# Hybrid encoder trunk, one core: the key products of the RWKV blocks are made by POOL in place of DVE

## The chip, the cores and the metric

The kernel runs on one core of one Trainium2 chip, in one launch. The metric is the device time of that launch in microseconds. Five engines share the work: PE (TensorE), DVE (VectorE), ACT (ScalarE), POOL (GpSimd) and SP (SyncE, which here only issues transfers). Each has its own instruction queue that it runs in order; they meet at semaphores.

## What is computed

An encoder of two layers on x (512 tokens of 1024 features, float32). A layer has a token mixer in two halves of 512 features: latent attention with four heads, and a bidirectional RWKV-7 group with eight heads of 64. A gated MLP with a width-3 convolution follows. The part that matters here, cut from the reference:

```python
kk = heads(k * k_k).astype(jnp.float32)
kk = kk * lax.rsqrt(jnp.sum(kk * kk, axis=-1, keepdims=True) + 1e-12)

def direction(xw, xa, d, reverse):
    w = rwkv_decay(xw, w0[d], w2[d])
    a = jax.nn.sigmoid(a0[d] + xa @ a2[d])
    k_d = k * (1 + (a - 1) * k_a)
    y = wkv7_scan(heads(r), heads(w), heads(k_d), heads(v), kk, heads(a), reverse)
    return y, k_d

y_f, k_f = direction(xw_f, xa_f, 0, False)
y_b, k_b = direction(xw_b, xa_b, 1, True)
...
k_bonus = 0.5 * (k_f + k_b)
bonus = jnp.sum(heads(r * k_bonus) * r_k, axis=-1, keepdims=True) * heads(v)
```

The kernel computes the scan in chunks of 64 tokens. For that, the key of each direction, `k_d`, is also divided by the running product of the decays up to its token. The key and the divided key are the two products that this change moves: the first is k times a factor, the second is the first times the inverse decay product.

## The kernel before

The 512 RWKV features are four blocks (RB = 4) of 128 features, that is of two heads; a tile is 128 features by 512 tokens. Each layer runs through these stages: norm; projections (19 tiles of weights, each split into a high and a low part of less mantissa, the high part by ACT, the low part by POOL in `rest_tile`); attention in two passes (`hp` 0 and 1); four RWKV rounds, one per block; the output projection (8 more tiles); and the MLP, whose weights ACT splits again and POOL (`rest_mlp`, first half) and DVE (second half) subtract.

The order on each engine is written out by hand. A round (`rwkv_round`) walks the scan of one block over its eight chunks (steps s = 0 to 7) on PE, with ACT and DVE taking each result out of PSUM. Between the steps DVE inverts the triangular matrices of the next block, and at the end of the round it prepares the block after that. This last part is the function `edge(l, nxt, early)`. It is called once after the attention and once after each of the first three rounds; in three of these four calls per layer a block is left to be prepared (`early` is true). In the texts below "edge 0" is the call after the attention, "edge 1" and "edge 2" the calls after the first and second round; they prepare blocks 1, 2 and 3. Block 0 is prepared during the last projections (b = 2 and 3 of the DVE loop).

For each direction d (0 forward, 1 backward) the preparation of a block is, with the lines of the profile:

- ACT: growth and inverse growth of the decays (L1081, L1086), the rate (L1076), and the key's factor f into the tile LW (`factor`, L1091). At edges 1 and 2 these come after the last step of the round; at edge 0 they are made during the second attention pass.
- DVE: `queries` (L1567 to L1573, four instructions), `removals` (L1579 and L1582; the second gives the product b), then `keys` (L1587: LW times k in place; L1589: that times the inverse decay product, into the second half of the tile BK), and `bonus` (L1593, L1595).

On DVE one edge is: queries and removals of d = 0, two diagonal copies (L1706), queries and removals of d = 1, `scan_ring` for chunk 1 of the block that comes next in the scan (L1711; it takes the chunk's products, called G1 below, out of PSUM), keys of both directions, bonus. The next round's first step (L1717, then L1711 for chunk 2) and the inversion's first instruction (L1622) follow.

On PE the same stretch is `level_rest` and the start of the round: the products of chunk 1 (L617), L576, then `rwkv_triangle` of d = 0 (L541, which needs b of d = 0), L587, the first solve (L674), the products of chunk 2 (L617, which need the bank that G1 is taken out of), the update (L684), and `rwkv_triangle` of d = 1. ACT copies the triangles out (L1105), and L1622 waits for these copies. The second half of BK is read by PE only a round later. The bonus is summed by PE at step 3 of the next round.

Names: `pre_v` is the semaphore of DVE's preparation, `pre_a` that of ACT's, `sc_p` that of the scan on PE ("Y" is its last step), `att_p` that of the attention on PE ("pv1" is its last product).

Of the kernel before, what the change touches and what calls it, by code (L numbers as in the profile page):

```python
# [39 lines left out]
RB = RW // P  # L40
# [58 lines left out]
def trunk(nc, x, c, pos, cst, prm, tiles, mlp, ada, mlaw, lora, out):  # L99
    ctx = ExitStack()  # L100
    with ctx:
# [199 lines left out]
        for i in range(10):  # L301
# [11 lines left out]
            if i in (7, 9):  # L313
# [9 lines left out]
        vr_a = steps("vr_a", ["vr"])  # L323
        pre_v = steps("pre_v", ["cw0", "cw1"] + [f"{n}{d}" for d in D2 for n in ("z", "zf", "r", "em", "bb", "b")]
                      + [f"{n}{d}" for d in D2 for n in ("kd", "k")])
        bon_v, bon_p = steps("bon_v", ["kbs", "kbr", "bon"]), steps("bon_p", ["BON"])
# [177 lines left out]
        def _(pe):  # L504
# [100 lines left out]
            def scan_gram(it, s):  # L605

                p = it % 2
                if s:
                    pe.wait_ge(sc_v.sem, sc_v.at(f"G{s - 1}", it))
                else:  # L610
                    pe.wait_ge(sc_v.sem, sc_v.before(f"G{NCH - 1}", it))
                    pe.wait_ge(pre_v.sem, pre_v.at("k1", it))
                for d in D2:
                    for h in range(2):
                        for e in range(2):
                            rows, half = slice(64 * e, 64 * e + 64), slice(64 * h, 64 * h + 64)
                            last = mm(PS[3 + e][half, d * P:(d + 1) * P], BK[p][d][rows, s, h, :], ZR[p][d][rows, s, :, :].rearrange("p a t -> p (a t)"),  # L617
                                      start=True, stop=True)
                own(sc_p, last, f"G{s}")
# [376 lines left out]
        def _(act):  # L996
# [260 lines left out]
            def out_norm_square(l, i):  # L1257

                if i >= 2:
                    act.wait_ge(pre_v.sem, pre_v.at("k1", l * RB + 1))  # L1260
                act.wait_ge(att_v.sem, att_v.at("o1", l * 2 + 1))
# [213 lines left out]
        def _(dve):  # L1475
# [81 lines left out]
            def decay_sum(it, d):  # L1557

                dve.wait_ge(ear_a.sem, ear_a.at(f"l{d}", it))
                own(pre_v, dve.tensor_tensor_scan(CW[d], scan_mask, LW[d], 0.0, ALU.mult, ALU.add), f"cw{d}")  # L1560

# [21 lines left out]

            def keys(it, b, d):

                dve.wait_ge(pre_a.sem, pre_a.at(f"f{d}", it))
                own(pre_v, TTT(KDD[d], LW[d], facing(mix(K0 + b), d), ALU.mult), f"kd{d}")  # L1587
                dve.wait_ge(pre_v.sem, pre_v.at(f"kd{d}", it))
                own(pre_v, TTT(BK[it % 2][d][:, :, 1, :], chunks(KDD[d]), chunks(PI[d]), ALU.mult), f"k{d}")  # L1589

            def bonus(it, b):

                own(bon_v, TTT(KDD[0], KDD[0], KDD[1][:, ::-1], ALU.add), "kbs")  # L1593
                dve.wait_ge(bon_v.sem, bon_v.at("kbs", it))
# [193 lines left out]
            def edge(l, nxt, early):  # L1788
# [11 lines left out]
                if early:  # L1800
                    for d in D2:
                        keys(new + 1, nxt + 1, d)
                    bonus(new + 1, nxt + 1)
# [33 lines left out]
            for l in range(DEPTH):  # L1837
# [58 lines left out]
                for b in range(RB):  # L1896
# [17 lines left out]
                    if b == 3:  # L1914
                        queries(first, 0, 1)
                        removals(first, 0, 1)
                        for d in D2:
                            keys(first, 0, d)
                        bonus(first, 0)
# [148 lines left out]
        def _(pool):  # L2068
            credit(pool, [spl_q, msp_q])

# [6 lines left out]
            def rest_mlp(n, q):  # L2077
# [3 lines left out]
                    msp_q.sem, msp_q.one("l0"))  # L2081

            for l in range(DEPTH):
                with pool.Fori(0, (NPROJ + 2) // 3) as i:
                    for t in range(3):
                        rest_tile(t, l * NTILE + i * 3 + t)

                pool.wait_ge(att_p.sem, att_p.at("pv1", l * 2 + 1))
                settle(pool, "pool")
                for t in range(NPROJ + 2, NTILE):  # L2090
                    rest_tile(t, l * NTILE + t)
# [97 lines left out]
```

## Time and profile before

| | us |
|---|---|
| median of 3 runs | 1761.25 |
| the three runs | 1763.83, 1757.83, 1761.25 |
| the profiled execution | 1759.34 |
| its span | 1757.4 |
| PE busy | 1594.0 (91%) |
| DVE busy | 1010.3 (57%) |
| ACT busy | 741.6 (42%) |
| POOL busy | 291.7 (17%) |

All times of the trace are counted from the start of the span. Engine rows read: line, engine, operation, tiles written and read, shapes, count. Layer 0 spans about 0 to 875 us and its edges lie near 275 to 286, 318 to 329 and 366 to 378; in layer 1 they lie near 1129 to 1140, 1171 to 1182 and 1220 to 1231. Between the projections and the output projection POOL has no work.

### The profile page before, as it was taken

The page shows a single profiled execution, that of the slowest core. Times are in us where ns is not written, and L with a number is a line of the kernel's source. Part 1 is how long each engine was busy: PE and PEld are TensorE (multiplying, and loading weights), DVE is VectorE, ACT ScalarE, POOL GpSimd, SP SyncE.
Part 4 walks back from the last instruction along what each step waited for, and adds up shares of the span by engine and source line. Part 5 has one row for each costly group of instructions (what it writes and reads, how often), then busy time and mean ns, then how long its engine had stood idle before and what let it go on. Part 6 is the DMA issues. An engine that isn't in the chain of part 4 may idle for free.

```text
span 1757.4 us, 29139 instructions
## 1 busy us (share of the span) xinstructions
PE 1594.0 (91%) x11824; PEld 1178.3 (67%) x11824; DVE 1010.3 (57%) x1517; ACT 741.6 (42%) x1217; POOL 291.7 (17%) x124
## 2 busy tenths in 40 slices
PE   2899878988989999989979998898899999999997
PEld 0677436666768888877757753465666788887885
DVE  6676776886257777644343356688651644444333
ACT  3455444776442223322334454476563323333222
POOL 1232000001212222212213410000013122222220
PEclk8899998999999999999989999889999999999999
DMA  7353121000325555533404200100004222222221
GB/s 312 108 189 120 63 97 38 3 3 2 112 85 202 186 186 186 188 128 113 146 1 153 84 28 1 37 3 3 2 1 144 72 95 95 92 90 82 96 95 72
DMA packets 34657, 163.06 MB, mean 93 GB/s; under 512 B 3840, under 2 KB 4096, under 8 KB 25856
## 3 DMA queue, kind: packets, MB, share of 16 engines
q1 hardware_dynamic: 34560, 161.65, 26.3%
q8 instruction: 75, 1.23, 0.3%
q14 instruction: 22, 0.18, 0.0%
HBM read 159.54 MB, written 2.10 MB: 92 GB/s over the span
## 4 chain that ended last, share of the span: by engine, by line
PE 54%; issue 30%; DVE 6%; ACT 5%; POOL 4%; DMA 0%; POOLq 0%; DVEq 0%; ACTq 0%
PE bank L511 8%; PE bank L513 8%; PE bank L512 8%; PE bank_pair L511 3%; PE bank_pair L513 3%; PE bank_pair L512 3%; POOL work_parts L2080 2%; PE bank_pair L913 2%; PE bank_pair L617 2%; POOL proj_weights_parts L2075 2%; PE bank L674 1%; PE bank L855 1%; PE bank L655 1%; PE bank L640 1%; PE bank L684 1%
## 5 line engine op out<-in xcount | busy, mean ns | idle before, releaser
L511 PE MATMUL bank<-work_parts,y_mix_parts 128*128 128x512 f32 x792 | 316.0, 399 | 22.3 <-DVE work_parts L1816 10.3
L1829 DVE TENSOR_TENSOR work_parts<-work,y_mix_parts 128x1024 fp32r<-128x1024 f32 x66 | 169.7, 2572 | 255.7 <-ACT y_mix_parts L1021 255.7
L513 PE MATMUL bank<-work_parts 128*128 128x512 f32 x792 | 315.7, 399 | 0.0
L2075 POOL TENSOR_TENSOR proj_weights_parts<-proj_weights,proj_weights_hi_parts 128x1024 fp32r<-128x1024 f32 x54 | 132.4, 2458 | 822.4 <-ACT proj_weights_hi_parts L1017 743.3
L2080 POOL TENSOR_TENSOR work_parts<-work,y_mix_parts 128x1024 fp32r<-128x1024 f32 x66 | 159.1, 2411 | 611.0 <-ACT y_mix_parts L1021 611.0
L1021 ACT ACTIVATE y_mix_parts<-work 128x1024 fp32r<-128x1024 f32 x132 | 133.0, 1054 | 262.3 <-DMA work<-mlp_dram 252.6
L512 PE MATMUL bank<-work_parts,y_mix_parts 128*128 128x512 f32 x528 | 208.9, 396 | 0.0
L511 PEld LDWEIGHTS bank<-work_parts,y_mix_parts 128*128 128x128 f32 x792 | 150.9, 191 | 60.2 <-issue 25.6
L513 PEld LDWEIGHTS bank<-work_parts 128*128 128x128 f32 x792 | 150.5, 190 | 35.8
L511 PE MATMUL bank<-work_parts,proj_weights_hi_parts 128*128 128x512 f32 x272 | 112.4, 413 | 25.7 <-DVE work_parts L1816 23.4
L512 PEld LDWEIGHTS bank<-work_parts,y_mix_parts 128*128 128x128 f32 x528 | 100.0, 189 | 24.1
L513 PE MATMUL bank<-work_parts,proj_weights_parts 128*128 128x512 f32 x272 | 108.7, 400 | 0.0
L513 PE MATMUL bank_pair<-work_parts 128*128 128x512 f32 x264 | 105.0, 398 | 0.0
L512 PE MATMUL bank<-mixer_inputs_parts,y_mix_parts 128*128 (+1 forms) x264 | 104.6, 396 | 0.0
L511 PE MATMUL bank_pair<-work_parts,y_mix_parts 128*128 128x512 f32 x264 | 104.6, 396 | 0.0
L1449 ACT ACTIVATE work<-work 128x512 f32<-128x512 f32 x44 | 27.8, 633 | 156.1 <-DVE work L2015 156.1
L1492 DVE CUSTOM_DVE_ANT_0 work<-work,c_act 128x1024 f32<-128x1024 f32 x64 | 75.7, 1219 | 14.1 <-DMA work<-ada_dram 14.0
L512 PE MATMUL bank<-work_parts,proj_weights_hi_parts 128*128 128x512 f32 x208 | 83.7, 402 | 0.0
L511 PEld LDWEIGHTS bank<-work_parts,proj_weights_hi_parts 128*128 128x128 f32 x272 | 52.3, 192 | 43.2 <-issue 27.9
L511 PE MATMUL bank_pair<-work_parts,proj_weights_hi_parts 128*128 128x512 f32 x160 | 71.1, 444 | 4.9 <-POOL proj_weights_parts L2075 4.9
L512 PE MATMUL bank_pair<-work_parts,y_mix_parts 128*128 128x512 f32 x176 | 69.1, 393 | 0.0
L771 PE MATMUL bank<-squares,constants 128*128 128x512 f32 x80 | 44.9, 690 | 21.6 <-ACT squares L1034 21.6
(292 smaller groups left out, 2976.1 us busy)
## 6 DMA issues: line engine op xcount, KB each, us to landing
work<-mlp_dram SPq DMA_DIRECT2D x66, 1024.0 KB, 4.9
work<-ada_dram SPq DMA_DIRECT2D x64, 512.0 KB, 4.8
proj_weights<-tiles_dram SPq DMA_DIRECT2D x57, 512.0 KB, 3.6
x_res<-ada_dram SPq DMA_DIRECT2D x24, 512.0 KB, 4.5
x_res<-x_dram SPq DMA_DIRECT2D x2, 2048.0 KB, 10.5
mixer_inputs<-ada_dram SPq DMA_DIRECT2D x8, 512.0 KB, 17.2
work<-mlaw_dram SPq DMA_DIRECT2D x4, 640.0 KB, 5.9
out_dram<-x_res SPq DMA_DIRECT2D x8, 256.0 KB, 2.2
```

What stands on the lines that cost most here:

```text
L511: mm(out, w_hi, x_hi, start=start, stop=False)
L512: mm(out, w_hi, x_lo, start=False, stop=False)
L513: return mm(out, w_lo, x_hi, start=False, stop=stop)
L617: last = mm(PS[3 + e][half, d * P:(d + 1) * P], BK[p][d][rows, s, h, :], ZR[p][d][rows, s, :, :].rearrange("p a t -> p (a t)"), start=True ...
L771: mm(PS[7][:, :], ones, sq[k % 2], start=(k == 0), stop=(k == KD - 1)).then_inc(nrm_p.sem, nrm_p.one(f"sum{k}"))
L913: last = mm(PS[4][:, :], VT_A[:, kb, e * P:(e + 1) * P], PTb[e][:, kb, :], start=(kb == 0), stop=(kb == 3))
L1021: F(MW_H[q][:, half], MW_IN[q][:, half], ACT.Identity).then_inc(msp_a.sem, msp_a.one(f"h{half}"))
L1449: F(TH[q], CV[q], ACT.Tanh, scale=0.5).then_inc(up_a.sem, up_a.one(f"th{q}"))
L1492: dve.tensor_tensor_reduce(out=slots[u], in0=slots[u], in1=CACT, scale=0.5, scalar=0.0, op0=ALU.mult, op1=ALU.add, accum_out=dots[:, u:u + ...
L1829: TTT(MW_L[q][:, 1], MW_IN[q][:, 1], plain(MW_H[q][:, 1]), ALU.subtract).then_inc(msp_v.sem, msp_v.one("l1"))
L2075: pool.tensor_tensor(ring_l[s], ring[s], plain(ring_h[s]), ALU.subtract).then_inc(spl_q.sem, spl_q.one(f"t{s}"))
L2080: pool.tensor_tensor(MW_L[q][:, 0], MW_IN[q][:, 0], plain(MW_H[q][:, 0]), ALU.subtract).then_inc(msp_q.sem, msp_q.one("l0"))
```

## The change

The four products of `keys` (two lines for two directions) leave DVE and are issued by POOL: 16 instructions per layer, 32 in all. POOL makes them in the order of the blocks, between the low parts of the last projection tile and of the first output tile. New waits:

- POOL waits for the factor f (as DVE did) and for k; for block 1 also for the end of the attention (pv1), for blocks 2 and 3 for the end of the round two before (Y), since BK is used by turns.
- DVE waits for both directions' keys (k1 of the new semaphore `pre_q`) ahead of `bonus`, and ahead of `decay_sum` for those of the block before.
- The scan on PE and a square on ACT wait on `pre_q` where they waited on `pre_v`.

```diff
             def decay_sum(it, d):
                 dve.wait_ge(ear_a.sem, ear_a.at(f"l{d}", it))
+                dve.wait_ge(pre_q.sem, pre_q.before("k1", it))
...
-            def keys(it, b, d):
-
-                dve.wait_ge(pre_a.sem, pre_a.at(f"f{d}", it))
-                own(pre_v, TTT(KDD[d], LW[d], facing(mix(K0 + b), d), ALU.mult), f"kd{d}")
-                dve.wait_ge(pre_v.sem, pre_v.at(f"kd{d}", it))
-                own(pre_v, TTT(BK[it % 2][d][:, :, 1, :], chunks(KDD[d]), chunks(PI[d]), ALU.mult), f"k{d}")
-
             def bonus(it, b):
 
+                dve.wait_ge(pre_q.sem, pre_q.at("k1", it))
...
                 scan_ring(new, 1)
                 if early:
-                    for d in D2:
-                        keys(new + 1, nxt + 1, d)
                     bonus(new + 1, nxt + 1)
...
         def _(pool):
-            credit(pool, [spl_q, msp_q])
+            credit(pool, [spl_q, msp_q, pre_q])
...
+            def keys(it, b, d):
+
+                pool.wait_ge(pre_a.sem, pre_a.at(f"f{d}", it))
+                pool.wait_ge(rkv_v.sem, rkv_v.at("k2", it))
+                own(pre_q, pool.tensor_tensor(KDD[d], LW[d], facing(mix(K0 + b), d), ALU.mult), f"kd{d}")
+                pool.wait_ge(pre_q.sem, pre_q.at(f"kd{d}", it))
+                own(pre_q, pool.tensor_tensor(BK[it % 2][d][:, :, 1, :], chunks(KDD[d]), chunks(PI[d]), ALU.mult), f"k{d}")
+
             for l in range(DEPTH):
-                with pool.Fori(0, (NPROJ + 2) // 3) as i:
+                with pool.Fori(0, NPROJ // 3) as i:
                     for t in range(3):
                         rest_tile(t, l * NTILE + i * 3 + t)
-
-                pool.wait_ge(att_p.sem, att_p.at("pv1", l * 2 + 1))
-                settle(pool, "pool")
-                for t in range(NPROJ + 2, NTILE):
+                rest_tile(NPROJ - 1, l * NTILE + NPROJ - 1)
+
+                for b in range(RB):
+                    if b == 1:
+                        pool.wait_ge(att_p.sem, att_p.at("pv1", l * 2 + 1))
+                        settle(pool, "pool")
+                    if b >= 2:
+                        pool.wait_ge(sc_p.sem, sc_p.at("Y", l * RB + b - 2))
+                    for d in D2:
+                        keys(l * RB + b, b, d)
+                for t in range(NPROJ, NTILE):
                     rest_tile(t, l * NTILE + t)
```

On DVE, the end of edge 1 of layer 0 and the start of the next round before. L1582 is the product b of d = 1, L1711 takes G1 (and, in its second row, the products of chunk 2), L1587 and L1589 are the keys, L1593 and L1595 the bonus, L1717 the first step's state and L1622 the start of the inversion:

```order
L1582 SCALAR_TENSOR_TENSOR work<-work 128x8x64
L1711 TENSOR_TENSOR work<-bank_pair,constants 128x512
L1587 TENSOR_TENSOR work<-work,mixer_inputs 128x512
L1589 TENSOR_TENSOR work<-work 128x8x64
L1587 TENSOR_TENSOR work<-work,mixer_inputs 128x512
L1589 TENSOR_TENSOR work<-work 128x8x64
L1593 TENSOR_TENSOR work<-work 128x512
L1595 SCALAR_TENSOR_TENSOR work<-work,derived,mixer_inputs 128x512
L1717 TENSOR_TENSOR rstd<-bank,chunk_ends 128x128
L1711 TENSOR_TENSOR rstd<-bank_pair,constants 128x512
L1622 STREAM_TRANSPOSE work<-work 64x1024
```

The same place on DVE in the changed kernel, whose lines have other numbers (L1583 is b, L1706 takes G1, L1588 and L1590 are the bonus, L1712 the state, L1617 the inversion):

```order
L1583 SCALAR_TENSOR_TENSOR work<-work 128x8x64
L1706 TENSOR_TENSOR work<-bank_pair,constants 128x512
L1588 TENSOR_TENSOR work<-work 128x512
L1590 SCALAR_TENSOR_TENSOR work<-work,derived,mixer_inputs 128x512
L1712 TENSOR_TENSOR rstd<-bank,chunk_ends 128x128
L1706 TENSOR_TENSOR rstd<-bank_pair,constants 128x512
L1617 STREAM_TRANSPOSE work<-work 64x1024
```

The four keys are gone between G1 and the bonus, and nothing else has moved on DVE.

On POOL, between the projections' weights and the MLP's, before (the first row stands for the low parts of the output tiles, the second for the first MLP tile):

```order
L2084 REGISTER_ALU
L2084 COMPARE_AND_BRANCH
L2075 TENSOR_TENSOR proj_weights_parts<-proj_weights,proj_weights_hi_parts 128x1024 x6
L2080 TENSOR_TENSOR work_parts<-work,y_mix_parts 128x1024
L2093 UNCONDITIONAL_BRANCH
```

The same place on POOL in the changed kernel, from the end of the loop over the projection tiles (L2066 is the low part of a tile, L2081 and L2083 are the keys; the pairs repeat eight times):

```order
L2086 REGISTER_ALU
L2086 COMPARE_AND_BRANCH
L2066 TENSOR_TENSOR proj_weights_parts<-proj_weights,proj_weights_hi_parts 128x1024
L2081 TENSOR_TENSOR work<-work,mixer_inputs 128x512
L2083 TENSOR_TENSOR work<-work 128x8x64
L2081 TENSOR_TENSOR work<-work,mixer_inputs 128x512
L2083 TENSOR_TENSOR work<-work 128x8x64
```

Sixteen products now stand in POOL's queue between the last projection tile and the output tiles.

## Rows read from the trace of the kernel before

**Rows 1.** The page, part 1: busy us (share of the span) and instructions.

```profile
PE 1594.0 (91%) x11824; PEld 1178.3 (67%) x11824; DVE 1010.3 (57%) x1517; ACT 741.6 (42%) x1217; POOL 291.7 (17%) x124
```

**Rows 2.** The page, part 4: shares of the chain that ended last, by engine.

```profile
PE 54%; issue 30%; DVE 6%; ACT 5%; POOL 4%; DMA 0%; POOLq 0%; DVEq 0%; ACTq 0%
```

**Rows 3.** Groups of DVE: shapes, count, busy us, mean ns, idle before: the keys.

```profile
L1589 DVE TENSOR_TENSOR work<-work 128x512 f32<-128x512 f32 x16 | 11.1, 691 | 0.6
...
L1587 DVE TENSOR_TENSOR work<-work,mixer_inputs 128x512 f32<-128x512 f32 x16 | 10.9, 683 | 0.0
```

**Rows 4.** Groups of POOL, same columns.

```profile
L2080 POOL TENSOR_TENSOR work_parts<-work,y_mix_parts 128x1024 fp32r<-128x1024 f32 x66 | 159.1, 2411 | 611.0 <-ACT y_mix_parts L1021 611.0
```

**Rows 5.** Timeline of POOL: start us, duration us, what, idle before and releaser.

```profile
67.28 7.00 POOL L2075 TENSOR_TENSOR proj_weights_parts<-proj_weights,proj_weights_hi_parts 128x1024 fp32r<-128x1024 f32 x3 [9.36 <-ACT proj_weights_hi_parts L1017]
...
157.84 2.77 POOL L2075 TENSOR_TENSOR proj_weights_parts<-proj_weights,proj_weights_hi_parts 128x1024 fp32r<-128x1024 f32 x1 [3.19 <-ACT proj_weights_hi_parts L1335]
```

**Rows 6.** Timeline of DVE beside these two, same columns.

```profile
67.72 1.96 DVE L1550 COPY lane_inverse<-constants 128x32 f32<-128x32 f32 x1
...
157.67 0.68 DVE L1567 TENSOR_TENSOR work<-mixer_inputs,work 128x504 f32<-128x504 f32 x1
158.27 2.38 DVE L1568 COPY work<-mixer_inputs 128x8 f32<-128x8 f32 x1
```

**Rows 7.** Timeline of ACT: the factors f of edges 1 and 2, both layers.

```profile
318.32 1.51 ACT L1091 ACTIVATE work<-work,derived 128x512 f32<-128x512 f32 x2
...
364.82 1.52 ACT L1091 ACTIVATE work<-work,derived 128x512 f32<-128x512 f32 x2
...
1171.26 1.51 ACT L1091 ACTIVATE work<-work,derived 128x512 f32<-128x512 f32 x2
...
1218.67 1.52 ACT L1091 ACTIVATE work<-work,derived 128x512 f32<-128x512 f32 x2
```

**Rows 8.** Timeline of DVE: edges 0, 1, 2 of layer 0, then 1, 2 of layer 1.

```profile
273.94 0.69 DVE L1952 COPY y_mix<-bank_pair 128x512 f32<-128x512 f32 x1 [8.39 <-PE bank_pair L913]
...
276.02 0.67 DVE L1567 TENSOR_TENSOR work<-mixer_inputs,proj_weights_hi 128x504 f32<-128x504 f32 x1
...
278.08 0.69 DVE L1582 SCALAR_TENSOR_TENSOR work<-work 128x512 f32<-128x512 f32 x1
...
320.35 0.69 DVE L1582 SCALAR_TENSOR_TENSOR work<-work 128x512 f32<-128x512 f32 x1
...
324.52 0.68 DVE L1711 TENSOR_TENSOR work<-bank_pair,constants 128x512 f32<-128x512 f32 x1
...
368.77 0.69 DVE L1582 SCALAR_TENSOR_TENSOR work<-work 128x512 f32<-128x512 f32 x1
...
1173.34 0.69 DVE L1582 SCALAR_TENSOR_TENSOR work<-work 128x512 f32<-128x512 f32 x1
...
1186.42 1.95 DVE L1622 STREAM_TRANSPOSE work<-work 64x1024 f32<-64x1024 f32 x1 [2.07 <-ACT work L1105]
...
1222.59 0.69 DVE L1582 SCALAR_TENSOR_TENSOR work<-work 128x512 f32<-128x512 f32 x1
```

**Rows 9.** Timeline of PE at the same edges.

```profile
278.83 1.10 PE L541 MATMUL bank<-work 64*32 64x64 f32 x64 [0.49 <-DVE work L1582]
...
322.44 1.10 PE L541 MATMUL bank<-work 64*32 64x64 f32 x64
...
327.16 0.48 PE L617 MATMUL bank_pair<-work 64*64 64x128 f32 x2
...
369.98 1.25 PE L541 MATMUL bank<-work 64*32 64x64 f32 x64
...
1176.10 1.93 PE L541 MATMUL bank<-work 64*32 64x64 f32 x64
...
1225.54 1.10 PE L541 MATMUL bank<-work 64*32 64x64 f32 x64
```

**Rows 10.** Chain that ended last, round 1 of layer 0: start us, us, what.

```profile
360.89 2.81 issue
```

More of the change, by code:

```diff
@@ L323, in trunk @@
         vr_a = steps("vr_a", ["vr"])
-        pre_v = steps("pre_v", ["cw0", "cw1"] + [f"{n}{d}" for d in D2 for n in ("z", "zf", "r", "em", "bb", "b")]
-                      + [f"{n}{d}" for d in D2 for n in ("kd", "k")])
+        pre_v = steps("pre_v", ["cw0", "cw1"] + [f"{n}{d}" for d in D2 for n in ("z", "zf", "r", "em", "bb", "b")])
+        pre_q = steps("pre_q", [f"{n}{d}" for d in D2 for n in ("kd", "k")])
         bon_v, bon_p = steps("bon_v", ["kbs", "kbr", "bon"]), steps("bon_p", ["BON"])
@@ L611, in scan_gram @@
                     pe.wait_ge(sc_v.sem, sc_v.before(f"G{NCH - 1}", it))
-                    pe.wait_ge(pre_v.sem, pre_v.at("k1", it))
+                    pe.wait_ge(pre_q.sem, pre_q.at("k1", it))
                 for d in D2:
@@ L1259, in out_norm_square @@
                 if i >= 2:
-                    act.wait_ge(pre_v.sem, pre_v.at("k1", l * RB + 1))
+                    act.wait_ge(pre_q.sem, pre_q.at("k1", l * RB + 1))
                 act.wait_ge(att_v.sem, att_v.at("o1", l * 2 + 1))
@@ L1916, in _ @@
                         removals(first, 0, 1)
-                        for d in D2:
-                            keys(first, 0, d)
                         bonus(first, 0)
@@ L2081, in rest_mlp, with own @@
                     msp_q.sem, msp_q.one("l0"))
+            def own(s, ins, name):
+                ins.then_inc(s.sem, s.one(name))
+            def keys(it, b, d):
[4 more added lines that the diff above has]
+                own(pre_q, pool.tensor_tensor(BK[it % 2][d][:, :, 1, :], chunks(KDD[d]), chunks(PI[d]), ALU.mult), f"k{d}")
             for l in range(DEPTH):
-                with pool.Fori(0, (NPROJ + 2) // 3) as i:
+                with pool.Fori(0, NPROJ // 3) as i:
                     for t in range(3):
                         rest_tile(t, l * NTILE + i * 3 + t)
-                pool.wait_ge(att_p.sem, att_p.at("pv1", l * 2 + 1))
-                settle(pool, "pool")
-                for t in range(NPROJ + 2, NTILE):
+                rest_tile(NPROJ - 1, l * NTILE + NPROJ - 1)
[8 more added lines that the diff above has]
+                for t in range(NPROJ, NTILE):
                     rest_tile(t, l * NTILE + t)
```

## The prediction

> **What bounds the kernel now.** I read the page's busy shares first: PE is busy for 91% of the span, DVE for 57%, POOL for 17% [rows 1]. The chain that ended last gives the order of importance: PE 54%, "issue" 30%, DVE 6%, ACT 5%, POOL 4% [rows 2]. So work taken from DVE is worth something only where a wait of PE's (or of ACT's on PE's behalf) ends last on DVE. The change touches only the RWKV preparation, so I then read the timelines of DVE, ACT and PE at the six edges (three per layer) and at the preparation of block 0, and looked on POOL's timeline for places where it runs beside DVE, because that is what the change makes more of.
>
> **What is removed.** DVE loses 16 instructions of 691 ns and 16 of 683 ns [rows 3], 22.0 us in all, or 2.75 us for each of the eight blocks. At an edge these four stand behind everything that PE waits for (b, the diagonals, G1). Behind them come the bonus, which PE wants three steps later, the state of step 0 and the products of chunk 2, and then L1622, the start of the inversion. That last one is the entry to the longest DVE chain of the round, and it is held by something else: at edge 1 of layer 1 DVE stood idle for 2.07 us until ACT's copy L1105 of the triangle [rows 8]. That copy hangs on PE's own sequence, which doesn't wait for the keys. So I cost the removal at nothing; the cover is this wait for L1105. For block 0 the same holds: after its preparation DVE waits for the attention's first products.
>
> **What is added.** POOL gets 32 products of 128x512. The nearest row is its 128x1024 subtraction, 2411 ns [rows 4]. Half of it, 1.2 us, is my value; the bounds are 1.2 (all of it in proportion to elements) and 2.4 (all of it fixed, or operands read backwards or with gaps at half the rate). I take the lower end since both inputs and the output are of the same kinds as in that row. Apart from the rows, the Trainium skill (GPSIMD Engine Reference, section 3.1) gives 4497 ns for a float32 tensor_tensor of 2048 elements; a line through that and the 2411 ns would make an estimate of 1.37 us here, and by it the sum below would be some 3 us larger. No run so far shows it.
>
> **What decides: the two engines hold each other up.** At 157.84 POOL starts the low part of a tile while DVE is in L1567 (157.67, 0.68 us). POOL's instruction takes 2.77 us in place of 2.41: it waits for DVE's to end. DVE's next instruction is a copy of only 8 columns, and it takes 2.38 us, until 160.65, just when POOL's ends at 160.61 [rows 5, 6]. A second place tells who comes next: POOL has three low parts in a row from 67.28 (7.00 us for the three, nothing lost), and DVE's copy of 32 columns, which began at 67.72, takes 1.96 us and ends at 69.68, that is behind the first of the three, not behind all [rows 5, 6]. So I read it as turns: a POOL instruction waits for the DVE instruction that runs, then DVE waits for the whole POOL instruction, then it gets one in. The Trainium skill says the same as a rule (SBUF — State Buffer, "Who interferes with whom"): a DVE instruction with two SBUF inputs contends with a GpSimd instruction that reads SBUF, and the later one blocks fully until the other ends. It speaks against this change; the rows at 157.84 agree. By the rule the queries and removals, which read two SBUF tiles, are all exposed, and taking G1 out of PSUM is not.
>
> The keys used to come behind the queries and removals on DVE. On POOL they start as soon as f is there, and that is beside them, ahead of what PE waits for. Edge by edge:
>
> Edge 0, both layers. f is long made; POOL waits for the last attention product, which also releases DVE's L1952 at 273.94 [rows 8]. The first key product runs from about 274.0 to 275.2, the second to about 276.5, and DVE's first query at 276.02 [rows 8] waits 0.5. The third and fourth come between the queries and removals: 2.4 more, so b of d = 0 is 2.9 late. PE's L541 waited 0.49 us for exactly this b [rows 9], so all of it is on the path: +2.9 per layer, +5.8. Layer 1 shows the same rows.
>
> Edge 1, layer 0. The first f ends near 319.0 (318.32 and half of the pair) [rows 7]. Three of the four POOL products get in ahead of b, which ended at 321.04 [rows 8]: 3.6 later is 324.6. L541 began at 322.44 [rows 9], so it is 2.2 late. The fourth product comes ahead of G1, which ended at 325.20 [rows 8] and now at 330.0, where PE's L617 began at 327.16 [rows 9]: 2.8 late. The later one counts: +2.8.
>
> Edge 2, layer 0. The first f ends near 365.6 [rows 7], earlier against DVE than at edge 1. The first POOL product falls mostly on G0 out of PSUM and costs 0.15; the other three cost 3.6. b ended at 369.46 [rows 8], now 373.2; L541 began at 369.98 [rows 9]: +3.2.
>
> Edge 1, layer 1: f near 1172.0 [rows 7], b from 1174.03 [rows 8] to 1177.6, against L541 at 1176.10 [rows 9]: +1.5. Edge 2, layer 1: f near 1219.4 [rows 7], b from 1223.28 [rows 8] to 1227.0, against L541 at 1225.54 [rows 9]: +1.5.
>
> Block 0, both layers: its products collide with the queries of the same block and with DVE's work at the last projection tiles, where DVE is idle for microseconds at a time waiting for ACT's evictions. The cover is that idle time; I cost it at nothing, with 1 us per layer as the upper bound.
>
> The new wait ahead of the bonus costs nothing if POOL is done by then: four products and as many turns of DVE make about 7 us from f, near 326 at edge 1, and G1 is then taken only at 330. Behind that wait stand the state of step 0, the products of chunk 2 and the inversion. The low parts of the first output tiles are now queued behind the keys of block 3, but they are wanted only in the last round. The wait in front of `decay_sum` is long met.
>
> **Sum.** 5.8 + 2.8 + 3.2 + 1.5 + 1.5 = 14.8 us. A delay at an edge is not taken up later in the round: the next round's chain starts from it, and both PE's scan and DVE's inversion are moved as one. Against the profiled execution's own time, 1759.34, that makes 1774.1; this execution lay 1.9 us under the median of the three runs, 1761.25, so I say 1774, about 0.7% slower.
>
> **Rivals.**
>
> 1. The two engines do not really collide here, or DVE, whose instructions stand close together, is served first and POOL gets in at the gaps. Then POOL's work is hidden and DVE's was not on the path. If DVE always goes first, POOL begins after G1 and the bonus waits 4.8 us for it in place of 2.75 us of keys, so the state of step 0 comes some 2 us late, and less than 1 us of it reaches PE: 1759 to 1765. For it: the rows at 157.84 are of a longer POOL instruction of another kind, and I saw few such places. Against it: the 8-column copy of 2.38 us [rows 6].
>
> 2. Faster. The 2.75 us come off the DVE chain that ends the round. At the end of round 1 PE waits 2.81 us [rows 10] for the inversion on DVE. If L1622 were started by DVE's own queue, each of six edges would give up to 2.75 us back, 16.5 in all: 1743. It decides from the point where DVE is not idle ahead of L1622; with 2.07 us of idle time [rows 8] it isn't there. Only if collisions are absent too would anything be left.
>
> 3. Much slower. A POOL product costs as much as one of twice the size, 2.4 us. Three or four of them at each edge are then 7 to 10 us on b and G1; with the same slacks taken off, about 7.6 + 7.6 + 7.6 + 8 + 7 + 6.3 = 44 us: 1803. A part of the way there leads the 1.0 us or so of clock that PE could lose in each of these stretches if it idles more.
>
> **How the numbers follow.** Turns with 1.2 to 1.4 us each, 1770 to 1780: 0.60, the forecast 1774. Slower than that, up to rival 3: 0.14. Rival 1: 0.20. Rival 2: 0.06. The range takes in rival 1 from its lower end and the lower half of the way to rival 3, and leaves out rival 2 and the rest of rival 3: 1759 to 1788. A measurement of this kernel can tell about 0.3% (5.3 us) from no change; slower by more than that holds 0.74, within it 0.20, faster 0.06.
>
> **What would show it.** In the profile of the changed kernel: the 32 products on POOL with about 1.2 us each where DVE is idle, and up to 1.9 where they wait for DVE; queries and removals on DVE at the edges at 1.9 us in place of 0.68, small copies at 1.2 and more; L541 waiting for b for about 3 us at edge 0; rounds between the edges as long as before. Wrong would be: edges in which the DVE instructions keep their 0.68 us; b in time; a wait ahead of the bonus of several us; or idle time ahead of L1622 that shrinks although nothing else moved.

## The result, and the profile after

The changed kernel took 1774.34 us (median of four runs, 1770.99 to 1779.29), the kernel before 1759.72 us (four runs, 1757.83 to 1763.83). The ratio is 1.0084, with a 95% interval of 1.0055 to 1.0114. So it is slower by 14.8 us (0.0084 x 1759.72), between 9.7 and 20.1. The profiled execution took 1770.99 us, with a span of 1769.2 us.

The page of the changed kernel, part 1 (busy us, share of the span, instructions), to be held against [rows 1]:

```profile
PE 1601.6 (91%) x11824; PEld 1183.2 (67%) x11824; DVE 1011.3 (57%) x1485; ACT 742.1 (42%) x1217; POOL 339.4 (19%) x156
```

DVE has 32 instructions fewer, which took 22.0 us [rows 3], and is busy for 1.0 us longer. What left it came back as time in which its other instructions are held. POOL has 32 more, in two groups of 16 (L2083 is alike, with a mean of 1510 ns). One of them, same columns as [rows 4]:

```profile
L2081 POOL TENSOR_TENSOR work<-work,mixer_inputs 128x512 f32<-128x512 f32 x16 | 23.9, 1495 | 381.6 <-PE bank_pair L913 204.6 <-issue 127.9 <-PE bank L633 42.7
```

About 1.5 us each on average, and the timeline of POOL at edge 0 of layer 0 shows why it is a mean of two things:

```profile
273.10 1.26 POOL L2081 TENSOR_TENSOR work<-work,mixer_inputs 128x512 f32<-128x512 f32 x1 [104.79 <-PE bank_pair L913]
274.45 1.27 POOL L2083 TENSOR_TENSOR work<-work 128x512 f32<-128x512 f32 x1
275.68 1.71 POOL L2081 TENSOR_TENSOR work<-work,mixer_inputs 128x512 f32<-128x512 f32 x1
277.47 1.67 POOL L2083 TENSOR_TENSOR work<-work 128x512 f32<-128x512 f32 x1
```

The timeline of DVE beside it (the counterpart of the first rows of [rows 8]; L1568 to L1574 are the queries, L1580 and L1583 the removals, L1583 is b, L1617 starts the inversion):

```profile
274.99 1.27 DVE L1568 TENSOR_TENSOR work<-mixer_inputs,proj_weights_hi 128x504 f32<-128x504 f32 x1
276.18 1.25 DVE L1569 COPY work<-mixer_inputs 128x8 f32<-128x8 f32 x1
277.34 0.68 DVE L1571 TENSOR_TENSOR work<-mixer_inputs,proj_weights_hi 128x512 f32<-128x512 f32 x1
277.94 1.22 DVE L1574 COPY chunk_ends<-proj_weights_hi 128x8 f32<-128x8 f32 x1
...
279.79 0.69 DVE L1583 SCALAR_TENSOR_TENSOR work<-work 128x512 f32<-128x512 f32 x1
...
290.97 1.98 DVE L1617 STREAM_TRANSPOSE work<-work 64x1024 f32<-64x1024 f32 x1 [2.17 <-ACT work L1105]
```

Read the two together. A POOL product with nothing in its way takes 1.26 us. L1568 is held until POOL's second product ends (275.72) and is done some 0.5 later (276.26); POOL's third product has to let it end and ends 1.13 us behind it; the copy of 8 columns, which takes 0.17 us alone, is held for all of that. Then one DVE instruction gets in (L1571), and the same happens once more: the fourth product takes 1.67, the next 8-column copy 1.22. These are the turns of the forecast.

What PE does with a b that comes late, in the timeline of PE (edges 0, 1 and 2 of layer 0, then the same of layer 1; the counterpart of [rows 9]):

```profile
280.54 1.93 PE L541 MATMUL bank<-work 64*32 64x64 f32 x64 [3.23 <-DVE work L1583]
...
325.41 1.10 PE L541 MATMUL bank<-work 64*32 64x64 f32 x64 [0.69 <-DVE work L1583]
...
331.62 1.13 PE L617 MATMUL bank_pair<-work 64*64 64x128 f32 x16 [1.26 <-DVE work L1706]
...
369.47 5.16 PE L558 MATMUL bank<-constants 128*128 128x512 f32 x6
...
377.70 1.26 PE L541 MATMUL bank<-work 64*32 64x64 f32 x64
...
1137.93 1.93 PE L541 MATMUL bank<-work 64*32 64x64 f32 x64 [3.25 <-DVE work L1583]
...
1183.89 1.93 PE L541 MATMUL bank<-work 64*32 64x64 f32 x64 [0.59 <-DVE work L1583]
...
1190.10 1.13 PE L617 MATMUL bank_pair<-work 64*64 64x128 f32 x16 [0.37 <-DVE work L1706]
...
1235.46 1.93 PE L541 MATMUL bank<-work 64*32 64x64 f32 x64 [1.06 <-DVE work L1583]
```

Edge 2 of layer 0 is not like the others: L541 stands there right behind PE's own work, with no wait for b. PE came to it late by itself, since the six matmuls of L558 took 5.16 us at a granted clock of 0.53, nearly the lower of its two levels (1.2 GHz). In before the same six took 2.74 at 1.00:

```profile
364.17 2.74 PE L558 MATMUL bank<-constants 128*128 128x512 f32 x6
```

The b of DVE ended at 377.64, 0.06 us ahead of L541.

To measure each edge I took the time from the start of DVE's first instruction in it (at edge 0 the last attention copy, at edges 1 and 2 the transpose that ends an inversion) to the start of the next inversion. The windows view with these stretches, before (stretch in us, its length, busy us of PE, PEld, DVE, ACT, POOL with counts, granted clock, DMA share, GB/s):

```profile
273.94:288.75 14.81, 11.58 (x370) 9.62 (x371) 12.82 (x26) 7.76 (x15) 0.00 (x0) 0.88 0.31 110
315.75:332.57 16.82, 15.11 (x379) 11.94 (x377) 14.06 (x25) 12.53 (x23) 0.00 (x0) 0.80 0.01 3
364.12:378.39 14.27, 13.17 (x378) 9.56 (x376) 14.03 (x25) 10.78 (x21) 0.00 (x0) 1.00 0.01 3
1127.54:1141.69 14.15, 11.78 (x369) 9.78 (x371) 12.82 (x25) 7.77 (x15) 0.00 (x0) 0.88 0.34 114
1168.70:1186.42 17.72, 16.31 (x379) 13.11 (x377) 14.19 (x25) 12.64 (x23) 0.00 (x0) 0.71 0.01 3
1217.97:1236.49 18.52, 17.15 (x377) 12.44 (x376) 14.17 (x26) 10.78 (x21) 0.00 (x0) 0.72 0.01 3
```

and of the changed kernel:

```profile
272.90:290.97 18.07, 13.54 (x370) 11.40 (x372) 13.07 (x22) 7.77 (x15) 5.88 (x4) 0.72 0.27 90
317.97:336.97 19.00, 15.65 (x377) 12.46 (x376) 15.71 (x22) 12.63 (x23) 6.28 (x4) 0.73 0.01 3
369.00:385.74 16.74, 15.67 (x380) 10.72 (x378) 14.92 (x21) 10.79 (x21) 6.29 (x4) 0.84 0.01 3
1130.28:1148.84 18.56, 14.01 (x356) 11.88 (x356) 13.09 (x22) 7.77 (x15) 5.88 (x4) 0.64 0.25 87
1176.56:1195.22 18.66, 16.30 (x379) 12.86 (x377) 15.60 (x22) 12.63 (x23) 6.16 (x4) 0.73 0.01 3
1226.76:1246.27 19.51, 18.12 (x379) 13.24 (x376) 14.92 (x21) 10.90 (x21) 6.29 (x4) 0.65 0.01 3
```

The lengths differ by 3.26, 2.18, 2.47, 4.41, 0.94 and 0.99 us, 14.25 us in all. The stretches between the edges (from each L1622 or L1617 to the next transpose that ends an inversion in the same layer, three per layer and six in all) add up to 173.35 us before and 174.73 us after. So the loss is at the edges, and nothing of it is taken up in the rounds. By the same two tables it has two parts. PE's busy time in the six stretches grew from 85.10 to 93.29 us, 8.2 us more for the same matmuls at a lower granted clock, and the time in which PE did nothing from 11.19 to 17.25 us, 6.1 us more. The spans differ by 11.8 us, less than the edges do: in this one pair of executions edge 0 began 1.04 us earlier (272.90 against 273.94), the stretch from the rounds of layer 0 to the attention of layer 1, in which nothing was changed, was some 5 us shorter, and the end some 2 us longer.

### The profile page after: what moved, and what is told of

It reads as the page before. It is cut to its first block, busy times and chain, and to the rows that moved or that the text cites. A ratio compares the mean times of both kernels' runs of the same rounds, so it can differ in the third digit from the quotient of the medians.

```text
span 1769.2 us, 29160 instructions
## 1 busy us (share of the span) xinstructions
PE 1601.6 (91%) x11824; PEld 1183.2 (67%) x11824; DVE 1011.3 (57%) x1485; ACT 742.1 (42%) x1217; POOL 339.4 (19%) x156
## 4 chain that ended last, share of the span: by engine, by line
PE 54%; issue 29%; DVE 9%; POOL 4%; ACT 4%; DMA 0%; POOLq 0%; DVEq 0%; ACTq 0%
PE bank L511 8%; PE bank L513 8%; PE bank L512 8%; PE bank_pair L511 3%; PE bank_pair L513 3%; PE bank_pair L512 3%; POOL work_parts L2071 2%; PE bank_pair L913 2%; PE bank_pair L617 2%; POOL proj_weights_parts L2066 2%; PE bank L674 1%; PE bank L855 1%; PE bank L684 1%; PE bank L655 1%; PE bank L640 1%
## 5 line engine op out<-in xcount | busy, mean ns | idle before, releaser
L2066 POOL TENSOR_TENSOR proj_weights_parts<-proj_weights,proj_weights_hi_parts 128x1024 fp32r<-128x1024 f32 x54 | 132.4, 2459 | 406.5 <-ACT proj_weights_hi_parts L1017 327.5
L2081 POOL TENSOR_TENSOR work<-work,mixer_inputs 128x512 f32<-128x512 f32 x16 | 23.9, 1495 | 381.6 <-PE bank_pair L913 204.6
```

The source lines that it names most:

```text
L2066: pool.tensor_tensor(ring_l[s], ring[s], plain(ring_h[s]), ALU.subtract).then_inc(spl_q.sem, spl_q.one(f"t{s}"))
L2081: own(pre_q, pool.tensor_tensor(KDD[d], LW[d], facing(mix(K0 + b), d), ALU.mult), f"kd{d}")
```

## The experiments

All ratios are to the kernel before, run beside them on the same chip. Its median there was 1763.65 us (removal, collision alone, without the collision, larger dose) and 1762.99 us (the last three). For each profile the sum of the six edge stretches is given too; it is 96.29 us before and 110.54 after. The expectations are times on the scale of a kernel before at some 1760 us; with the two medians at 1763 and more, the ratios are what to hold against them.

**A second look at both kernels, unchanged,** on another chip.

> The kernel before, unchanged, for a second profile. The stretches from the last attention output or the end of one inversion to the start of the next summed to 96.3 us in the first profile, with edge 2 at 14.3 us in layer 0 and 18.5 us in layer 1, at granted clocks of 1.00 and 0.72. If the clock level at an edge is chance, single stretches differ by 2 to 4 us between two profiles of the same kernel while the sum stays within some 5 us of 96; if it belongs to the place, edge 2 is again short in layer 0 and long in layer 1.

> The changed kernel, unchanged, for a second profile. The same six stretches summed to 110.5 us in the first. Theory: again 108 to 113, with DVE's and POOL's instructions interlocked as before, whatever the clock does.

Measured: one execution each, 1766.43 and 1783.94 us; edges 97.81 and 110.10 us. The sum of the edges repeats to about 1.5 us, better than the whole time does, so it is what I compare single profiles by. Edge 2 of before is again short in layer 0 and long in layer 1 (14.24 and 18.29 us), and L558 at edge 2 of layer 0 takes 2.74 us in before and 5.20 in the changed kernel once more. So the level of the clock at edge 2 came back with the kernel in these two looks. A single edge repeats less well: edge 1 of before took 18.30 and 16.67 us here, 16.82 and 17.72 in the first profile.

**The removal alone.** The key products are left out everywhere, so the scan works on keys that were never made.

```diff
                 if early:
-                    for d in D2:
-                        keys(new + 1, nxt + 1, d)
                     bonus(new + 1, nxt + 1)
...
             def bonus(it, b):
+                dve.wait_ge(pre_a.sem, pre_a.at("f1", it))
```

> The kernel before, with the four key products left out on every engine (the bonus and the scan read what lies in their tiles). It asks what DVE's 22 us of keys were worth. Theory (they stand behind everything PE waits for, and the inversion waits for ACT's copy): within 3 us of the kernel before, 1757 to 1763; DVE's idle time ahead of L1622 grows by about 2.7 us at each edge. Rival (they lie on the path that ends the round): up to 16 us faster, 1743.

Measured: 1762.14 us, ratio 0.9992 [0.9973, 1.001]; edges 92.02 us, nearly all of the 4.3 us below before at edge 2 of layer 1 (below). Taking the keys off DVE is worth nothing that can be measured, even if nobody makes them. The expected growth of the idle time ahead of the inversion was wrong: 2.7 us at each of six edges would be 16, and there are 4.2. The groups of DVE for the inversion and for the state of a step, before:

```profile
L1622 DVE STREAM_TRANSPOSE work<-work 64x1024 f32<-64x1024 f32 x8 | 15.7, 1959 | 8.5 <-ACT work L1105 8.5
...
L1717 DVE TENSOR_TENSOR rstd<-bank,chunk_ends 128x128 f32<-128x128 f32 x56 | 16.2, 289 | 58.4 <-PE bank L684 58.0
```

and of this kernel (the same two under other numbers):

```profile
L1623 DVE STREAM_TRANSPOSE work<-work 64x1024 f32<-64x1024 f32 x8 | 15.6, 1952 | 12.7 <-ACT work L1105 12.7
...
L1718 DVE TENSOR_TENSOR rstd<-bank,chunk_ends 128x128 f32<-128x128 f32 x56 | 16.3, 290 | 69.2 <-PE bank L684 68.9
```

The idle time ahead of the inversion grew from 8.5 to 12.7 us. Most of the removed time went one step earlier, into the wait of the state for PE's L684, from 58.0 to 68.9 us over all steps (at edge 1 of layer 0 it is 3.22 us, where before has none). Rival 2 had next to nothing to win from.

**The collision alone.** DVE keeps its keys as before. POOL makes four multiplies per block at blocks 1 to 3, of constants, into a tile that nobody uses, at the times at which the changed kernel makes the keys.

```diff
+            def beside(it, b, d):
+                pool.wait_ge(pre_a.sem, pre_a.at(f"f{d}", it))
+                pool.tensor_tensor(beside_out, CST[:, 0:SEQ], scan_mask, ALU.mult)
...
+                pool.tensor_tensor(beside_out, CST[:, 0:SEQ], scan_mask, ALU.mult)
```

> The kernel before with its keys on DVE, and beside them POOL makes four multiplications of 128x512 per block for blocks 1 to 3, under the same waits as the keys in the changed kernel, from constants into an unused tile. Nothing is moved; only the company of POOL is added. Theory (the two engines hold each other up in turns): b is as late as in the changed kernel, so 1773 to 1780, some us above it at most since DVE still has the keys to do behind. Rival (the loss of the changed kernel comes from its new waits and from the order of the products, not from POOL running beside DVE): 1760.

Measured: 1774.81 us, ratio 1.0066 [1.0044, 1.0088]; edges 109.04 us. POOL reads only constants here and writes what nobody reads, and there is no new wait on DVE (one was added on ACT, in the last round of a layer, behind these edges), and still DVE's rows at edge 1 of layer 0 are those of the changed kernel. Timeline of DVE, changed kernel:

```profile
323.70 1.65 DVE L1583 SCALAR_TENSOR_TENSOR work<-work 128x512 f32<-128x512 f32 x1
325.27 2.90 DVE L1701 COPY work<-work 32x512 f32<-32x512 f32 x2
```

and of this experiment, the same instructions:

```profile
324.36 1.65 DVE L1585 SCALAR_TENSOR_TENSOR work<-work 128x512 f32<-128x512 f32 x1
325.93 2.90 DVE L1709 COPY work<-work 32x512 f32<-32x512 f32 x2
```

Of the 14.25 us at the edges 12.75 are there, and the intervals of the two ratios overlap. So the time goes to two engines in each other's way, not to DVE's new semaphore waits and not to a result that comes too late. The slow matmuls are part of it: at edge 2 of layer 0 the six of L558 (here L559) take 5.18 us, as in the changed kernel.

**The same without the collision.** In the changed kernel POOL makes the keys of blocks 1 to 3 only when DVE has taken G1.

```diff
+                    if b:
+                        pool.wait_ge(sc_v.sem, sc_v.at("G1", l * RB + b - 1))
                     for d in D2:
                         keys(l * RB + b, b, d)
```

> The changed kernel, with POOL's keys of blocks 1 to 3 waiting until DVE has taken G1 of that edge. Theory: the queries and removals run undisturbed, L541 has b in time as before; DVE then waits 5.4 us ahead of the bonus (four products of 1.27 and the hops), so the state of step 0 and chunk 2 come about 3 us later than before; of that PE feels 1 to 2 us at the tight edges: 1762 to 1768. Rival (what costs is the number of products on POOL, wherever they stand): as the changed kernel, 1774.

Measured: 1769.72 us, ratio 1.0034 [1.0019, 1.0048]; edges 103.37 us. More than half of the loss is gone (0.84% to 0.34%), and what is left is mostly the wait that rival 1 described, at a higher price than rival 1 gave it: 7.1 us over the six edges, where it let less than 1 us at an edge reach PE. Timeline of POOL, then of DVE, at edge 1 of layer 0:

```profile
327.48 1.27 POOL L2081 TENSOR_TENSOR work<-work,mixer_inputs 128x512 f32<-128x512 f32 x1 [39.13 <-DVE work L1706]
```

```profile
332.70 0.69 DVE L1588 TENSOR_TENSOR work<-work 128x512 f32<-128x512 f32 x1 [5.36 <-POOL work L2083]
```

With DVE idle, each product takes 1.27 us, and DVE waits 5.36 us for the four of them. At edge 2 of layer 0 the granted clock is 1.00 here, as in before, so the longer stretch there (17.05 us against 14.27) comes with no drop of the clock.

**A larger dose.** The divided key is made twice, so POOL has six products per block in place of four.

```diff
                 pool.wait_ge(pre_q.sem, pre_q.at(f"kd{d}", it))
+                own(pre_q, pool.tensor_tensor(BK[it % 2][d][:, :, 1, :], chunks(KDD[d]), chunks(PI[d]), ALU.mult), f"ka{d}")
+                pool.wait_ge(pre_q.sem, pre_q.at(f"ka{d}", it))
                 own(pre_q, pool.tensor_tensor(BK[it % 2][d][:, :, 1, :], chunks(KDD[d]), chunks(PI[d]), ALU.mult), f"k{d}")
```

> The changed kernel, with the second product of each direction (the divided key) made twice on POOL, so six instructions per block in place of four. Theory: each further product that stands ahead of b or of G1 costs its 1.27 us and the later ones fall behind b; one more ahead of b or G1 at edge 0 and two more ahead of G1 at edges 1 and 2 give 1.3 to 2.5 us at each of six edges, +8 to +15 on the changed kernel: 1782 to 1789. Rival (only the first collision or the start of POOL costs, or PE's clock does it all): within 3 us of the changed kernel, 1771 to 1777.

Measured: 1783.77 us, ratio 1.0124 [1.0097, 1.0151]; edges 120.37 us, 9.8 more than in the changed kernel for twelve more products at the edges, 0.8 us for each. The first four at an edge cost 14.25 us in all, 0.6 us each. By the ratios the time grew by some 7 us on the changed kernel, a little less than the 8 to 15 expected. Timeline of DVE at edge 1 of layer 0, behind the diagonal copies:

```profile
328.39 1.64 DVE L1568 TENSOR_TENSOR work<-mixer_inputs,proj_weights_hi 128x504 f32<-128x504 f32 x1
329.95 1.23 DVE L1569 COPY work<-mixer_inputs 128x8 f32<-128x8 f32 x1
```

Here the queries of d = 1 are held as well, which in the changed kernel kept their 0.68 and 0.17 us.

**Does it depend on what POOL's instruction reads?** As the second experiment, but POOL fills a tile (128x2048) where that one multiplies, so it reads nothing.

```diff
-                pool.tensor_tensor(beside_out, CST[:, 0:SEQ], scan_mask, ALU.mult)
+                pool.memset(beside_out, 0.0)
```

> As the run with POOL's multiplications beside the kernel before, but POOL writes zeros (four memsets of 128x2048 per block, blocks 1 to 3, same waits, unused tile) and reads nothing. Theory (DVE's second SBUF operand is what collides with POOL's reads; so says the Trainium skill, SBUF, Who interferes with whom): queries and removals keep their 0.68 us, and the time is 1757 to 1765; DVE's small copies may still be held. Rival (any POOL instruction holds DVE for its whole length): every DVE instruction that stands beside a memset takes longer by it, 1770 or more.

Measured: 1770.84 us, ratio 1.0039 [1.0016, 1.0063]; edges 104.72 us. I expected no loss, and there is half of one. Timeline of POOL at edge 0 of layer 0, then of DVE:

```profile
277.79 1.80 POOL L2093 MEMSET proj_weights_hi<- 128x2048 f32 x1
...
281.52 1.96 POOL L2093 MEMSET proj_weights_hi<- 128x2048 f32 x1
```

```profile
277.90 0.67 DVE L1570 TENSOR_TENSOR work<-mixer_inputs,proj_weights_hi 128x504 f32<-128x504 f32 x1
278.49 1.14 DVE L1571 COPY work<-mixer_inputs 128x8 f32<-128x8 f32 x1
278.57 1.06 DVE L1573 TENSOR_TENSOR work<-mixer_inputs,proj_weights_hi 128x512 f32<-128x512 f32 x1
...
279.96 0.69 DVE L1585 SCALAR_TENSOR_TENSOR work<-work 128x512 f32<-128x512 f32 x1
280.57 3.19 DVE L1709 COPY work<-work 32x512 f32<-32x512 f32 x2
```

The instructions with two inputs run through a fill (L1570 in 0.67 us and L1585 in 0.69) unless they stand right behind a held copy, as L1573 does, and b is in time at this edge: L541 waits for it 0.49 us, as in [rows 9]. But a copy is held until the fill ends: the 8-column copy L1571 until 279.63, and the pair of diagonal copies takes 3.19 us in place of 0.85. G1 stands behind them, and the next products wait for that:

```profile
280.71 1.10 PE L542 MATMUL bank<-work 64*32 64x64 f32 x64 [0.49 <-DVE work L1585]
...
287.21 1.13 PE L618 MATMUL bank_pair<-work 64*64 64x128 f32 x16 [0.75 <-DVE work L1714]
```

The multiplications of the second experiment hold instructions with two inputs too. The two kinds of POOL instruction differ in length and operation as well, so that the reading alone makes this difference is not shown. My expectation had the two-input products right and named small copies as possibly held, but it put no price on that and left out the diagonal copies, behind which G1 stands.

**Can the change be saved?** Twice I tried to give DVE something to do while POOL works. First, to the version that waits for G1, with the bonus moved behind the first step of the next round:

```diff
+                            bonus(new, nxt)
...
-                if early:
-                    bonus(new + 1, nxt + 1)
```

> The changed kernel, with POOL's keys waiting for G1 as in the run before, and the bonus moved on DVE behind the state of step 0 and the products of chunk 2, ahead of the inversion. Theory: the state and chunk 2 no longer wait for POOL; keys and bonus end 6.8 us after G1, where the inversion used to start 5.6 to 9 us after G1, so it is late by 1 to 2 us at three of six edges: 1760 to 1766. Rival (late keys cost as much as early ones): 1774.

Measured: 1765.92 us, ratio 1.0017 [0.9995, 1.0038]; edges 98.57 us. With the wait ahead of the bonus two thirds of what the version before it lost at the edges are gone. Then with the first products of block 1 made before the end of the attention as well, where their inputs are long there:

```diff
+                        for d in D2:
+                            keys(l * RB + 1, 1, d, "kd")
...
-                    for d in D2:
-                        keys(l * RB + b, b, d)
+                    for part in ("kd", "k") if b != 1 else ("k",):
+                        for d in D2:
+                            keys(l * RB + b, b, d, part)
```

> As the run with the late bonus, and the first products (factor times k) of block 1 are made by POOL before the end of the attention, as soon as the factors are there; only the two divided keys wait for it. The order on POOL is first products of both directions, then the divided keys. Theory: edge 0 loses its lateness of 1 to 1.6 us in both layers: 1759 to 1764, no different from the kernel before within the measurement. Rival (the products now hold up DVE within the attention, which is on the path there): 2 us or more above the run with the late bonus.

Measured: 1762.89 us, ratio 0.9993 [0.9972, 1.0013]; edges 98.91 us. The expected gain at edge 0 did not come: its two stretches are 15.61 and 15.78 us, after 15.80 and 15.72 without the early products, so nothing shows that these helped. The kernel has all of the key products on POOL at no cost that can be measured, and it gains nothing either, since the first experiment leaves nothing to gain. No version beats the kernel before.

## Why the prediction was right, point by point

The time was forecast at 1774, slower by 0.7%, and came out at 1774.34, slower by 0.84%. The mechanism, two engines that hold each other up in turns ahead of what PE waits for, was right. Several terms were off in size and three steps were wrong: the cover of the removal, the number of products ahead of b at edge 1, and the clock, which the sum leaves out. The sum came out well because the errors have both signs. That the time fits to 0.3 us is luck: the 14.8 us are 0.84% and were added to the profiled execution; on the median of 1761.25 they would have made 1776, and the 0.7% is only the distance of 1774 from that median.

- **The removal is worth nothing.** Held as a price: 0.9992 without any keys. Its cover was read wrong, from one edge for all. The wait for L1105 took up 4.2 us of the 22.0; 10.9 went into the wait of the state for PE's L684. At edge 2 of layer 0 the kernel before has no idle time ahead of L1622 at all, and there the removal does give something back, 0.36 us without the keys (13.91 against 14.27). The 2.81 us of rival 2 are an "issue" in [rows 10], which names no releaser, so that PE waits for the inversion there was not shown by the row.
- **A product costs 1.2 us.** Nearly: 1.26 to 1.27 us where nothing disturbs it, 5% more than in proportion to the 2411 ns of [rows 4]. The estimate of 1.37 us from the Trainium skill (GPSIMD Engine Reference, section 3.1) was too high by 8%. Operands with gaps cost nothing extra: L2083, which writes every second chunk, takes 1.27, L2081 takes 1.26. Rival 3 falls by these rows.
- **Turns.** Held on DVE and POOL, at every edge; a held product of DVE takes up to 1.65 us at the edges, and not the 1.9 that the prediction named. The rule of the Trainium skill (SBUF — State Buffer, "Who interferes with whom"), that an instruction of DVE with two SBUF inputs and one of GpSimd that reads SBUF block each other fully, agrees with L1583's 1.65 us in place of 0.69, and beside a fill L1585 keeps its 0.69.
- **Edge 0: +2.9.** b and L541 are 2.75 us late by the stretch's start (280.54 - 272.90 against 278.83 - 273.94), as said. The inversion is 3.26 us late, and 4.41 us in layer 1. What comes on top of b fits the clock, which the term left out: PE had stood idle, and its next products ran slower.

The windows view of before around b and the triangles, and then of the changed kernel, same columns as above:

```profile
278.80:282.50 3.70, 2.65 (x131) 2.43 (x132) 3.60 (x9) 2.33 (x6) 0.00 (x0) 1.00 0.21 83
```

```profile
277.30:280.50 3.20, 0.01 (x2) 0.00 (x0) 3.17 (x6) 1.46 (x3) 1.76 (x2) 0.73 0.40 161
280.50:284.20 3.70, 3.66 (x128) 3.48 (x128) 3.60 (x9) 1.07 (x2) 0.00 (x0) 0.50 0.00 0
```

After 3.2 us with next to no work the granted clock is 0.50, that is 1.2 GHz, where it was 1.00 (2.4 GHz) before, and the 64 matmuls of L541 take 1.93 us in place of 1.10. I had this "1.0 us or so" only among the rivals.

- **Edge 1, layer 0: +2.8.** Measured 2.18. Here a step was wrong: I put three products ahead of b, and there were two (321.46 and 323.12 start ahead of it; b is 2.1 us late by the stretch's start, not 3.6). The first f ended at the same place as in before (3.31 us behind the stretch's start), but the 8-column copy L1574 and the product behind it, L1580, got in within one turn, where I had counted a turn for each. The third product and the last one fell on the diagonal copies, 2.90 us for the pair. L541 is so only 0.75 us late, and the later effect decides, as said: G1, and L617 2.24 us late (331.62 - 317.97 against 327.16 - 315.75), for which 2.8 stood.
- **Edge 2, layer 0: +3.2.** Measured 2.47, and the path is not the one forecast alone. L541 is 2.84 us late by the stretch's start (377.70 - 369.00 against 369.98 - 364.12), and b is 3.30 late, which with the slack of 0.52 would make L541 2.8 late. But PE did not wait for it: its own work ahead, L558 above all, was 2.83 us late at L617 already, by the lower clock. Either would have been enough by itself, so the forecast term can't be told from the clock here.
- **Edges 1 and 2, layer 1: +1.5 each.** Measured 0.94 and 0.99. At edge 1 it is again two products ahead of b, and L541 is not late at all by the stretch's start (7.33 us behind it, 7.40 before); what remains is L617, which waits for G1 and is 0.75 late; the forecast had this edge on b. At edge 2 L541 is 1.13 late and waits for b.
- **Block 0: nothing.** Held. The collisions are there. Timeline of DVE in the changed kernel:

```profile
162.08 1.67 DVE L1583 SCALAR_TENSOR_TENSOR work<-work 128x512 f32<-128x512 f32 x1
...
181.77 0.69 DVE L1916 TENSOR_TENSOR proj_weights<-work,cos_sin 128x512 f32<-128x512 f32 x1 [3.27 <-PE bank L872]
```

DVE then waits for PE for 3.27 us anyway. L1916 began 0.95 us earlier than its counterpart in before, and so had DVE's first query of this block (156.71 against 157.67): nothing was lost between the two.
- **The bonus's wait: nothing.** Held. At edge 1 of layer 0 POOL is done at 327.9, and the bonus begins at 331.49, directly behind G1.
- **Nothing is taken up later.** Held: 173.35 and 174.73 us between the edges.

Edge by edge that is 14.25 us against 14.8. The misses are +0.4 and +1.5 us at the two edges 0 and -0.6, -0.7, -0.6 and -0.5 us at the others. In the second looks the six differences are 2.34, 0.49, 2.89, 3.35, 2.13 and 1.09 us, 12.29 in all. So one edge repeats to some 1.7 us only, and a miss of half a microsecond there says nothing about its term; what can be read is the sum, and in the timelines which wait ended last.

**What stays open.** How the loss divides into clock and waiting is known only as a sum: 8.2 us of the same matmuls running longer and 6.1 us without work, where the forecast had waits alone. The clock drop at edge 2 of layer 0 comes with the collision: POOL's company alone brings it (5.18 us for the six matmuls), and POOL's products behind G1 don't (2.74). By what step the collision brings it, no run tells. Edge 2 of layer 1 takes 18.5 us in before (18.3 in the second look) and 19.5 after, but 14.26 without the keys and 16.0 to 17.6 in five of the others; with the larger dose it takes 20.1. In both looks at before these six matmuls take 4.44 us there, and 2.74 without the keys. Why is open as well, and since this edge was slow before already, the +1.0 there is less certain as a price than the terms of edge 0.

## What to carry to other kernels

Before moving elementwise work from DVE to POOL, look up in the chain and in the waits whether DVE's end is ever what ends a wait; if it isn't, the removal is worth nothing, however busy DVE is. Look at each place by itself: the wait that covers one edge was missing at another. Then count what DVE has queued beside POOL's new instructions: each one can hold up a DVE instruction by nearly its own length, small copies too, and that lands on whoever waits for DVE there. Where that is PE, ask also what PE's next products cost at the lower clock; here they took 8.2 us more, and PE's idle time grew by 6.1. If the move must be made, let POOL start behind the results that PE waits for, and let DVE's first need of POOL's result be several microseconds later; both together took the loss from 0.84% to one that can't be told from nothing.

## What the runs showed of the hardware

- An 8-column copy on DVE, 0.17 us alone, took 1.25 us beside a POOL product: it waits for the whole of it. POOL waits too: 1.27 us became up to 1.79.
- A POOL fill holds copies on DVE to its end (3.19 us for a pair that takes 0.85), but a DVE product of two inputs beside it took its usual 0.67 to 0.69 us, unless it stood right behind a held copy (1.06).
- In the fills a product behind a held copy started before the copy ended (278.57, with the copy ending at 279.63), so the loss there was smaller than the copy's own row says.
- After 3.2 us of idle time of PE at edge 0 the granted clock was 0.50, and the 64 matmuls of L541 took 1.93 us in place of 1.10. The inversion came 0.5 us (layer 0) and 1.7 us (layer 1) later than the 2.75 us of b alone. That the clock alone is this difference was not tested apart.
- Six matmuls of 128x512 (L558) took 2.74 us at a granted clock of 1.00 and 5.16 at 0.53.
